# A 4 KB load by the sync engine in each of the first 381 slots of a gather loop

**Trace summary.** How to read it: one execution, slowest core, us unless ns; L and a number is a source line. 1 busy time by engine, 2 the same in 40 slices (tenths; PEclk the granted TensorE clock), 3 DMA queues, 4 the chain that set the end, 5 groups by cost and what they waited for, 6 DMA issues and landing times.

```text
span 3609.5 us, 40438 instructions
## 1 busy us (share of the span) xinstructions
PE 2951.6 (82%) x14096; PEld 1978.7 (55%) x14096; DVE 2279.9 (63%) x4939; ACT 1090.3 (30%) x2864; POOL 1827.0 (51%) x1672
## 2 busy tenths in 40 slices
PE   9999989999995766666666426799999967999995
PEld 7878876666562332332332204567776645777771
DVE  3440047876067586877877778866666677666665
ACT  3320035553123224323324212223232312322322
POOL 3332212221026666666666666676656665665556
PEclk9999999999998777778877666699999866999997
DMA  4322254332359998999999999999999999999998
GB/s 148 117 88 94 93 210 146 96 108 92 156 231 368 338 376 321 354 371 361 365 361 357 400 339 355 358 386 409 409 409 409 395 347 333 393 409 409 409 409 348
DMA packets 312859, 1089.82 MB, mean 302 GB/s; under 512 B 33232, under 2 KB 56400, under 8 KB 309344
## 3 DMA queue, kind: packets, MB, share of 16 engines
q0 software_dynamic: 221184, 805.40, 58.3%
q1 hardware_dynamic: 91488, 282.04, 20.7%
HBM read 1051.59 MB, written 35.72 MB: 301 GB/s over the span
## 4 chain that ended last, share of the span: by engine, by line
PE 21%; DMA 12%; DVE 11%; POOL 10%; issue 9%; another core or an unknown queue 7%; ACT 3%; POOLq 0%; ACTq 0%; DVEq 0%
DMA arena<-in_v_dram,idx_v 10%; PE small L1924 5%; POOL arena L1773 5%; PE acc L1806 5%; PE wide L1941 4%; POOL arena L1757 3%; DVE arena L2341 3%; POOL far_rows L1757 2%; DVE far_rows L2341 2%; DVE arena L2613 1%; DMA far_rows<-in_u_dram,idx 1%; PE wide L1846 1%; DMA arena<-in_u_dram,idx 1%; PE wide L1831 1%
## 5 line engine op out<-in xcount | busy, mean ns | idle before, releaser
L1773 POOL DMA_INDIRECT arena<-in_v_dram,idx_v x752 | 793.8, 1056 | 697.7 <-PE acc L1806 377.3
L1806 PE MATMUL acc<-arena 128*32 128x512 f32 x3008 | 495.8, 778 | 425.9 <-DMA arena<-in_v_dram,idx_v 234.3
L1757 POOL DMA_INDIRECT arena<-in_u_dram,idx x480 | 491.6, 1024 | 343.2 <-DVE idx L2574 191.2
L1806 PEld LDWEIGHTS acc<-arena 128*32 128x32 f32 x3008 | 100.4, 128 | 691.4 <-issue 546.0
L1924 PE MATMUL small<-pwq 128*128 128x256 f32 x2048 | 468.1, 382 | 5.7 <-issue 4.3
L1924 PEld LDWEIGHTS small<-pwq 128*128 128x128 f32 x2048 | 387.4, 191 | 88.1 <-issue 32.5
L2341 DVE CUSTOM_DVE_ANT_0 arena<-arena,wide 128x1024 f32<-128x1024 f32 x294 | 354.9, 1215 | 64.4 <-DMA arena<-in_u_dram,idx 36.9
L2341 DVE CUSTOM_DVE_ANT_0 arena<-arena,h 128x1024 f32<-128x1024 f32 x186 | 226.6, 1224 | 206.4 <-DMA arena<-in_u_dram,idx 184.1
L1757 POOL DMA_INDIRECT far_rows<-in_u_dram,idx x288 | 298.2, 1035 | 90.8 <-issue 84.8
L2341 DVE CUSTOM_DVE_ANT_0 far_rows<-far_rows,wide 128x1024 f32<-128x1024 f32 x176 | 212.6, 1215 | 64.3 <-DMA far_rows<-in_u_dram,idx 38.4
L2101 ACT ACTIVATE arena<-comb,w_v 128x32 f32<-128x32 f32 x768 | 199.2, 311 | 169.6 <-remote 91.1
(11 more groups left out here) (376 smaller groups left out, 4975.1 us busy)
## 6 DMA issues: line engine op xcount, KB each, us to landing
pwq<-in_uT_dram SPq DMA_DIRECT2D x128, 512.0 KB
pwq<-in_v_dram SPq DMA_DIRECT2D x128, 512.0 KB
arena<-in_w_nat_dram SPq DMA_DIRECT2D x6, 2048.0 KB, 8.8
nat_dram<-stage SPq DMA_DIRECT2D x48, 256.0 KB, 2.1
arena<-in_v_dram,idx_v POOLq DMA_INDIRECT x752
scanT_dram<-stage SPq DMA_DIRECT2D x22, 512.0 KB, 2.9
arena<-in_w_tr_dram SPq DMA_DIRECT2D x18, 512.0 KB, 3.8
arena<-csT_dram SPq DMA_DIRECT2D x8, 1024.0 KB, 5.2
```

The lines of the kernel that those rows point to most:

```text
L1757: pool.indirect_dma_start(out=u_row(g), out_offset=None, in_=peer_u, in_offset=bass.IndirectOffsetOnAxis(ap=idx[:, t % KEPT, n:n + 1], axis=0)
L1773: pool.indirect_dma_start(out=v_row(g), out_offset=None, in_=peer_v, in_offset=bass.IndirectOffsetOnAxis(ap=idx_v[:, t % KEPT, n:n + 1], a ...
L1806: last = pe.matmul(acc[c * QUAD:(c + 1) * QUAD, half * 512:(half + 1) * 512], spread_row(at), v_row(at)[:, half * 512:(half + 1) * 512], s ...
```

**Timings so far.**

| | before |
|---|---|
| time, median of 3 runs | 3602.31 us (3581.03 to 3608.64) |
| span of the profiled execution | 3609.5 us |
| busy share: PE, DVE, ACT, POOL | 82%, 63%, 30%, 51% |
| gather queue (q0) | 221184 packets, 805.40 MB, 58.3% of 16 engines |
| SyncE's queue (q1) | 91488 packets, 282.04 MB, 20.7% of 16 engines |
| mean granted TensorE clock | 0.878 |

**Computes.**

```python
def peer_ffn(h, w_q, sub_keys, u, v):
    ...                       # scores, two top-16, gates
    def per_block(inp):
        xb, eb, gb = inp
        act = jnp.einsum('bthkd,btd->bthk', u[eb], xb).astype(jnp.float32)
        w = (gb * jax.nn.gelu(act, approximate=False)).astype(v.dtype)
        return jnp.einsum('bthk,bthkd->btd', w, v[eb])
```

**Modification.** SyncE gets one more transfer per slot for slots 0 to 380: 16 rows of 256 bytes of the constant `ident` go from HBM to a new SBUF tensor `aside` that nothing reads. Each waits for the landing of the one before and for the dot product of its slot. At the end SyncE waits for the last of them.

```diff
--- before.py
+++ after.py
@@ -66,6 +66,7 @@
 STAGE_AT = {0: 0, 2: 1, 13: 10, 14: 11, 16: 13, 17: 14, 18: 15, 20: 16, 31: 25, 33: 26, 34: 27, 35: 28, 36: 29, 38: 30,
             40: 31, 51: 40, 53: 41, 54: 42, 56: 44, **{4 + q: 2 + q for q in range(8)}, **{22 + q: 17 + q for q in range(8)},
             **{42 + q: 32 + q for q in range(8)}}
+ASIDE_SLOTS = 1
 GATHERED = 6
 DENSE = TILES - GATHERED
 DT = DENSE * P
@@ -1439,6 +1440,7 @@
         row_first = iota[:, NKEYS:NKEYS + TOPK]
         eps = sb("eps3", [P, 1], F32)
         h2 = sb("h2", [P, 2, D], F32)
+        aside = sb("aside", [2 * TOKENS, P // 2], F32)
         scores = work[:, 0:2 * D]
         probs = work[:, 2 * D:3 * D]
         pqT = probs.rearrange("p (h t) -> p h t", t=P)
@@ -1551,6 +1553,7 @@
         front_step, pick_step = sem("front_step"), sem("pick_step")
         tail_step = sem("tail_step")
         part_kept, part_step = sem("part_kept"), sem("part_step")
+        aside_loaded = sem("aside_loaded")
 
         SLOTS = GATHERED * PICKS
         PICKS_AT = FRONTS_AT + (TILES - 2) * SPAN + STAGE_SLOTS + CHUNK_SLOTS + 1
@@ -1708,8 +1711,16 @@
                     sp.dma_start(dst, source).then_inc(consts_loaded, 16)
                 sp.dma_start(wqT, a["wqT"]).then_inc(wqT_loaded, 16)
                 sp.dma_start(pwq[:, :, :], a["peer_wq"]).then_inc(pwq_loaded, 16)
+                def load_aside(n):
+                    if n > 0:
+                        sp.wait_ge(aside_loaded, 16 * n)
+                    sp.wait_ge(dot_done, n * ASIDE_SLOTS + 1)
+                    sp.dma_start(aside[:, :], a["ident"][0:2 * TOKENS, 0:P // 2]).then_inc(aside_loaded, 16)
+
                 next_h1(1)
                 for slot in range(SLOTS):
+                    if slot < DENSE_AT and slot % ASIDE_SLOTS == 0:
+                        load_aside(slot // ASIDE_SLOTS)
                     if slot == VALUES_AT + KC:
                         sp.wait_ge(first_done, FIRST_ALL)
                         sp.dma_start(ln[:, :, :], a["ln"]).then_inc(ln_loaded, 16)
@@ -1741,6 +1752,7 @@
                     store_y3(GATHERED + e, GATHERED + e, last_h2[:, e, :])
                 store_y3(GATHERED - 1, TILES, h2[:, (GATHERED - 1) % 2, :])
                 sp.wait_ge(y3_stored, 16 * TILES)
+                sp.wait_ge(aside_loaded, 16 * ((DENSE_AT - 1) // ASIDE_SLOTS + 1))
 
             @block.gpsimd
             def _(pool):
```

**Estimate beforehand.** DMA transfers, busy 95%, were taken to bound the gather stretch. Small packets at 0.1 us per slot made 38 us, a third absorbed by holes, leaving about 26 us on top of about 3602 us: 3628 us, range 3596 to 3705.

**Outcome.** Change in run time: +4.6%.

| | before | after |
|---|---|---|
| time, median of 5 runs | 3602.92 us (3581.03 to 3608.64) | 3765.87 us (3758.96 to 3789.23) |
| ratio, 95% interval | | 1.0465 [1.0434, 1.0496] |
| span of the profiled execution | 3609.5 us | 3787.2 us |
| busy: PE, DVE, POOL | 2951.6, 2279.9, 1827.0 us | 2949.0, 2272.7, 1839.6 us |
| mean granted TensorE clock | 0.878 | 0.862 |

The kernel became 163 us slower. No engine in the table has more work: the busy times agree within 13 us. The time went into waits. The profiled execution of the kernel after is the slowest of its five (3789.23 us), so the two traces differ by 177.7 us and not by 163.

The account below looks back on a forecast made before the run.

Parts of the forecast that it names:

- The stretch is bound by the gathers: From the first dot at 1056 us to slot 380 near 2205 us, transfers bound more than any engine, holes about 5%.
- The small packets are the likely price: Gather stretch: two more small packets per DMA engine and slot, 50 ns each, 38 us in all, about 26 us after holes.
- A 4 KB load lands in 2 to 3 us, just inside a slot: Gather stretch: each added load's landing was put at 2 to 3 us, against a slot of 3.0 us.
- SyncE's order: In SyncE's program, each load waits for the previous landing and a dot, so h1 loads and h2 stores behind can come late.
- the second path: The waits of SyncE's chained loads delaying its h1 loads and h2 stores, named after the packets' price of about 26 us.
- the strongest way to a much slower time: Gather stretch: at a 3.3 us round trip, SyncE needs 108 us more for 381 loads; fronts follow, ending near 3670 us.
- The slack is about 45 us, 15 slots per front: In SyncE's queue, an h1 load has 15 slots, about 45 us, before its front stage begins.
- The range of 3596 to 3705 us: Whole kernel: the span given around the predicted time of 3628 us.
- A chance of 0.42 for slower by over 1%: Whole kernel: 0.42 for slower by over 1%, beside 0.55 for within 1% and 0.03 for faster by over 1%.

**Why the prediction was wrong.**

The main cause: each small load waited for the landing of the one before, and while gathers ran a landing took mostly 3.1 to 5.3 us (4.72 and 4.82 us in one stretch) while a slot, one pick of 128 tokens, lasts 3.0 us. SyncE, which also issues the load of h1 for the next front (the attention and top-16 of a following tile), fell behind, and TensorE waited six times for h1, 190.3 us together, where it had never waited for it before; behind it the gathers stopped. With four small loads allowed to be under way, all 381 kept, the kernel took 3611 us instead of 3766 (ratio to before 1.0015 [0.9984, 1.0047]); with the h1 load held back until 4 slots into the front that needs it, and no small load at all, it took 3674 us.

Point by point:

- *The stretch is bound by the gathers.* Right before the change: DMA engines busy 95%. It didn't bound it afterwards: they were busy 84%, with holes (slices of 25 us in which few bytes moved) down to 45 GB/s, one at each front. The stretch was also read 25 us too long: the dot of slot 380 begins at 2180 us and not near 2205, so a slot is 2.95 us. That changes nothing here.
- *The small packets are the likely price, two per engine and slot, 50 ns each, about 26 us after a third falls into holes.* The count was right, the size not: with four loads under way 10310 added packets took about 12 ns each, so 2 x 12 ns x 381 = 9 us, and the time moved by 0.15% (interval -0.16% to 0.47%), which isn't clear of noise. This term was too big, and it wasn't the one that mattered.
- *A 4 KB load lands in 2 to 3 us, just inside a slot.* This is the step that failed: under gathers it took mostly 3.1 to 5.3 us, and 3.5 us on average over the 45 loads between two h1 loads (158.66 us). So the forecast of 3628 us put SyncE's order at nothing. The 2 to 3 us were set against the wait for a 512 KB store (24.2 / 4 = 6.1 us), with far too much taken off for its bytes. The same wait was 2.3 us (11.4 us in five) in the changed kernel, where it fell into the quiet holes, and the 512 KB load of h1 landed after 3.4 us there but mostly after 7 us where the gathers ran (h1 held back, no small loads). So most of the 6.1 us was the load on the engines, not the transfer's bytes, and a small load pays nearly all of that too: 4.7 us against 1.5 us in the holes.
- *SyncE's order was named as the second path, and as the strongest way to a much slower time, ending near 3670 us.* The mechanism was right and its size too small, because 3.3 us per load was assumed. It was also reckoned as one lag that grows over 381 slots. At 4.7 us a load that sum would give 381 x 4.7 = 1791 us, some 640 us more than the stretch had, and 163 were measured. For the lag is held down at each front: h1 comes late, the gathers stop, the loads shrink to 1.5 us and SyncE makes up what it lost in that front. The price is the longer cycle of a front, from 136.0 us before, (1867.15 - 1323.25) / 4, to 162.4 us after, (2074.96 - 1425.22) / 4, both as the mean distance of the h1 loads. Six times 26.4 us are 158 us. The dots of the two traces agree: they are 5 us apart at slot 0, 164 us at slot 380 (2179.6 against 2344.0 us), and the rest of the 177.7 us between these two executions falls behind it and wasn't followed. An estimate of the cycle from the rows: in 136 us of gathers 29 loads land at 4.7 us, the other 16 take 24 us at 1.5 us in the hole, and the store of h2 2.8 us, together 163 us (the trace has 10 to 13 loads as short as that in a cycle, and some between).
- *The slack is about 45 us, 15 slots per front.* Right: at the first late front SyncE issued h1 73 us behind the dot of its slot, 28 us more than the slack, and TensorE waited 31 us. With a load every second slot SyncE kept up with the dots, and the kernel took 3604 us. The cost isn't proportional to the loads; between these two spacings, 3 and 6 us, lies the point where a chain of such landings outlasts the slots.
- *The range of 3596 to 3705 us.* Its top was set from a round trip a little above a slot. A chance of 0.42 for slower by over 1% was too low where the whole case hung on 3.0 us against an unmeasured landing time.

The Trainium skill, page "DMA: Bandwidth & Descriptors", section "Latency and other measured facts", gives an HBM access latency of 0.2 us on average and 2 us at high load. This case's traces agree in direction: 1.5 us for the whole round trip in the holes against 4.7 us under gathers, a difference of 3.2 us; how much of it is HBM and how much is waiting behind gather packets isn't separated by any run here. The same page of the Trainium skill, section "Anatomy of one DMA — SWDGE (gpsimd) path", puts the fixed cost of a GpSimd transfer near 2.0 us and calls it about constant. SyncE's small loads run on another queue than GpSimd's gathers (q1 and q0 in the profile), so they don't test that figure; their own time wasn't constant, from 1.5 us in the holes to 4.7 us under gathers.

**What to carry to other kernels.**

In a chain of transfers, each waiting for the last, what decides is the round trip under the load of that stretch, not the bytes: if it outlasts the time between two transfers, the chain falls behind. Read it from a small transfer in that stretch, or take the wait for a large one there and subtract only what its bytes take on a quiet chip. Here that would have been 6.1 us less the 1.9 us between the quiet landings of 512 KB and 4 KB (3.4 and 1.5 us), an estimate of 4.2 us. The round trip times the number of transfers is no forecast of the loss, though: the stall lightens the load and shortens the round trip (4.7 to 1.5 us), so reckon one cycle with both. Then look at what stands behind the chain in the same engine's program: an idle engine's waits are harmless until a load that others need comes late. Four places in turn removed the loss here; two may do, at an estimated 4.7 / 2 = 2.4 us a load, but no run tried that.

**What the runs showed of the hardware that was not expected.**

- A 4 KB load's landing took 1.5 us with the DMA engines quiet and 4.7 to 4.8 us in one stretch with two gather streams running, on a queue that had no other transfer under way.
- One row of 256 bytes landed after 1.15 us at best, 16 rows after 1.4 to 1.5 us; under gathers mostly 2.7 to 4.2 us against 3.1 to 5.3 us.
- Some 10310 small packets on SyncE's queue took about 12 ns each of a DMA engine's time, and 321 such loads in 1000 us left the DMA engines' total at 357 GB/s, against 359 before (the gathers alone 342.95 MB against 345.90).
